# Modulation panels in a new order, context steps at other places, and the last two attentions by pairs of heads

## What was changed

Four things. (1) The order of the modulation panels and of their loads: up to two panels stand behind each of the first projection panels, the others are spread over the stick-breaking and retention steps. (2) The constants and `x` are requested when the eighth 1 MB load has landed, and the table `first` (1 MB) after the first modulation; all three were requested at the start. (3) Ten context steps stand at another point: one leaves layer 0's last expert pass and nine leave layer 1's expert passes; one more is at each router's point b, two more at the seam ln0b, four at ln1b and two at a new point, rms2a. On VectorE and ScalarE the steps of ln0b stand behind the modulation. (4) In the attentions of layers 2 and 3 a turn takes two heads for one block of 128 queries, and their score products alternate between the two halves of the partitions; a turn took one head for two blocks.

```diff
@@ -72,9 +72,10 @@
     return np.concatenate([v[edge - 1] - v[edge] for v in (home, room)])
-CTX_PLAN = {"even": 2, "ln0a": 2, "route0a": 2, "route0b": 3, "ln0b": 2, "ln1a": 2, "route1a": 2, "route1b": 3}
-MOE_PLAN = (("111212111",) * 6 + ("211000000",),
-            ("111111111", "000101010", "111111111", "000101010", "111111111", "000101010", "111111111", "332000000"))
+CTX_PLAN = {"even": 2, "ln0a": 2, "route0a": 2, "route0b": 4, "ln0b": 4, "ln1a": 2, "route1a": 2, "route1b": 4,
+            "ln1b": 4, "rms2a": 2}
+MOE_PLAN = (("111212111",) * 6 + ("111000000",),
+            ("111111111", "000100000", "111111111", "000100000", "111111111", "000100000", "111111111", "221000000"))
 CONST = {}
...
@@ -480,32 +481,38 @@
         ada_jobs(0, 0, 4)
         job("adafin0a", 1)
+        ada_jobs(0, 4, 5)
         for g in range(7):
             job(f"even.{g}", 2 if g in (2, 5) else 4, panel(a["even_w_in"][0], g))
-            ada_jobs(0, 4 + g, 5 + g)
-            if g >= 3:
-                ada_jobs(1, g - 3, g - 2)
-        ada_jobs(0, 11, 12)
-        job("adafin0b", 1)
-        for b in range(2):
-            job(f"sbS{b}", 4)
-            ada_jobs(1, 4 + 3 * b, 6 + 3 * b)
-            job(f"sbR{b}", 4)
-            ada_jobs(1, 6 + 3 * b, 7 + 3 * b)
-            job(f"sbO{b}", 2)
-        job("retS", 4)
+            if g < 4:
+                ada_jobs(0, 5 + 2 * g, min(7 + 2 * g, 12))
+            elif g == 4:
+                job("adafin0b", 1)
+            if g >= 4:
+                ada_jobs(1, 2 * g - 8, 2 * g - 6)
+        job("sbS0", 4)
+        ada_jobs(1, 6, 9)
+        job("sbR0", 4)
+        ada_jobs(1, 9, 10)
+        job("sbO0", 2)
+        job("sbS1", 4)
         ada_jobs(1, 10, 12)
         job("adafin1a", 1)
         job("adafin1b", 1)
+        job("sbR1", 4)
+        ada_jobs(2, 0, 1)
+        job("sbO1", 2)
+        job("retS", 4)
+        ada_jobs(2, 1, 3)
         job("retO", 4)
-        ada_jobs(2, 0, 2)
+        ada_jobs(2, 3, 5)
         job("retM", 2)
-        ada_jobs(2, 2, 4)
         job("adafin2a", 1)
+        ada_jobs(2, 5, 7)
         job("retV", 2)
-        ada_jobs(2, 4, 8)
+        ada_jobs(2, 7, 9)
         ctx_jobs("even")
-        ada_jobs(2, 8, 12)
+        ada_jobs(2, 9, 12)
         job("out0.0", 4, panel(a["even_w_out"][0], 0))
         job("adafin2b", 1)
         job("out0.1", 4, panel(a["even_w_out"][0], 1))
...
@@ -552,13 +559,14 @@
         job("ln1b", 2)
         ctx_jobs("ln1b")
-        assert not todo, todo
-        x_banks(ALL_BANKS)
         for L in (2, 3):
             w_in = a["swa_w_qkv_2"][0] if L == 2 else a["na_w_qkv_2"][0]
             w_o = a["swa_w_o_2"][0] if L == 2 else a["na_w_o_2"][0]
             job(f"rms{L}a", 1)
             if L == 2:
+                ctx_jobs("rms2a")
+                assert not todo, todo
+                x_banks(ALL_BANKS)
                 steps2 = []
...
@@ -590,7 +598,7 @@
             down_jobs(L)
-        SEQ = [(h, qb) for h in range(HQ) for qb in range(2)]
+        SEQ = [(2 * (n // 2) + d, n % 2) for n in range(HQ) for d in range(2)]
         SB0 = {2: DIFF_HEADS, 3: DIFF_HEADS + len(SEQ)}
         NB = {2: 0, 3: 10}
         RMS_N = {2: (5, 6), 3: (7, 8)}
...
@@ -951,7 +959,7 @@
                 ada(0, 0, 4)
                 pe.wait_ge(const_in, 16)
                 ada_sums(0, "a")
-                pe.wait_ge(first_in, 32)
+                ada(0, 4, 5)
                 pe.wait_ge(u_act, 4)
                 pe.wait_ge(u_dve, 4)
                 rhs = lambda k: u[:, 0, k]
...
@@ -960,11 +968,12 @@
                         project_tokens(f"even.{g}", 1, 0, 512)
                     else:
                         project(f"even.{g}", rhs, S)
-                    ada(0, 4 + g, 5 + g)
-                    if g >= 3:
-                        ada(1, g - 3, g - 2)
-                ada(0, 11, 12)
-                ada_sums(0, "b")
+                    if g < 4:
+                        ada(0, 5 + 2 * g, min(7 + 2 * g, 12))
+                    elif g == 4:
+                        ada_sums(0, "b")
+                    if g >= 4:
+                        ada(1, 2 * g - 8, 2 * g - 6)
                 for b in range(2):
                     for i in range(4):
                         h = 4 * b + i
...
@@ -1246,24 +1260,29 @@
             def attention(L):
                 for n in range(HQ + 3):
                     if n < HQ:
-                        d, kv = n % 2, n // 4
-                        at = slice(64 * d, 64 * d + 64)
-                        if L == 2:
-                            q = wq[at, n // 2]
-                            own = (kx if kv % 2 == d else kxs)[at, kv // 2]
-                            far = (ck if kv % 2 == d else cks)[at, kv // 2]
-                        else:
-                            q, own, far = nq[at, n // 2], nk[at, n // 2], nkc[at, n // 2]
-                        for qb in range(2):
-                            one_tile(T(f"aS{L}.{n}", qb), lambda o: [
-                                (o[:, 0:S], q[:, P * qb:P * qb + P], own),
-                                (o[:, S:2 * S], q[:, P * qb:P * qb + P], far)])
+                        tiles = [T(f"aS{L}.{n}", d) for d in range(2)]
+                        for t in tiles:
+                            open_tile(t)
+                        for far in range(2):
+                            for d in range(2):
+                                at = slice(64 * d, 64 * d + 64)
+                                kv = n // 2 // 2
+                                if L == 2:
+                                    q = wq[at, n // 2]
+                                    own, kept = (kx, ck) if kv % 2 == d else (kxs, cks)
+                                    keys = (kept if far else own)[at, kv // 2]
+                                else:
+                                    q, keys = nq[at, n // 2], (nkc if far else nk)[at, n // 2]
+                                qb = n % 2
+                                r = mm(B(tiles[d])[:, S * far:S * far + S], q[:, P * qb:P * qb + P], keys)
+                                if far:
+                                    r.then_inc(filled[bank_of[tiles[d]]], 1)
                     if 2 <= n < HQ + 2:
                         v = n - 2
-                        for qb in range(2):
-                            t = T(f"aT{L}.{v}", qb)
-                            z = zbuf[L][(2 * v + qb) % 6]
-                            pe.wait_ge(soft_p, SB0[L] + 2 * v + qb + 1)
+                        for d in range(2):
+                            t = T(f"aT{L}.{v}", d)
+                            z = zbuf[L][(2 * v + d) % 6]
+                            pe.wait_ge(soft_p, SB0[L] + 2 * v + d + 1)
                             o = open_tile(t)
                             for kb in range(4):
                                 r = pe.transpose(o[:, P * kb:P * kb + P], z[:, P * kb:P * kb + P], ident)
...
@@ -1311,6 +1330,8 @@
             def second(L):
                 rms_sums(f"rms{L}a", RMS_N[L][0])
+                if L == 2:
+                    ctx("rms2a")
                 ru = u_in(U_N[L][0])
                 if L == 2:
                     for g in range(3):
...
@@ -1536,6 +1558,7 @@
             def odd():
                 modulate(1, 0)
+                ctx("ln0b")
                 for g in range(2):
                     for i in range(4):
                         t = 4 * g + i
...
@@ -1608,7 +1631,8 @@
                 with act.Fori(0, n) as i:
                     one_pass(i + PASSES[l], lambda at: None)
                 layer_norm(f"ln{l}b", 2, l)
-                ctx(f"ln{l}b")
+                if l:
+                    ctx("ln1b")
             def rms(L, half, name):
                 if half == 0 and L == 2:
...
@@ -1706,13 +1731,13 @@
                     copy_tile(GU(L, n), hidden[:, n], S, ACT.Silu)
             act.dma_start(cols[:, :], a["cols"]).then_inc(cols_in, 16)
-            act.dma_start(const[:, :], a["const"]).then_inc(const_in, 16)
-            act.dma_start(x, a["x"]).then_inc(first_in, 16)
-            act.dma_start(first, a["first"]).then_inc(first_in, 16)
             act.wait_ge(cols_in, 16)
             f(cond[:, :], cols[:, 0:24], ACT.Silu).then_inc(cond_done, 1)
+            act.wait_ge(loaded[loads[7][0]], 16)
+            act.dma_start(const[:, :], a["const"]).then_inc(const_in, 16)
+            act.dma_start(x, a["x"]).then_inc(x_in, 16)
             act.wait_ge(const_in, 16)
-            act.wait_ge(first_in, 32)
+            act.wait_ge(x_in, 16)
             even()
             experts(0)
             odd()
...
@@ -1892,22 +1917,20 @@
                 step(ts(tiny[:, 8:9], C("swa_gq"), 0.125, None, ALU.mult))
                 step(ts(tiny[:, 9:10], C("na_gq"), 0.125, None, ALU.mult))
                 dve.wait_ge(const_in, 16)
-                dve.wait_ge(first_in, 32)
+                dve.wait_ge(x_in, 16)
                 modulate(0, 0)
-                ada(0, 4, 5)
+                ada(0, 4, 7)
```

(56 more changed lines are left out.)

## The program it belongs to

```python
for l in range(DEPTH):                                   # block one
    mod = (cond @ w_ada[l] + b_ada[l])[:, None, :]
    sh1, sc1, g1, sh2, sc2, g2 = jnp.split(mod, 6, axis=-1)
    u = x * (1.0 + sc1) + sh1
    ...                                                  # even: stick-breaking + retention; odd: differential
    x = layer_norm(alpha * x + (1.0 + g1) * mix, ln1_g[l], ln1_b[l])
    u = x * (1.0 + sc2) + sh2
    f = hierarchical_moe(u, ...)                         # 32 experts, top 2 of one group
    x = layer_norm(alpha * x + (1.0 + g2) * f, ln2_g[l], ln2_b[l])
for i in range(DEPTH):                                   # block two; hc is the context stream, 256 tokens
    a = modulate(h, g_mix[i], sh1, sc1)
    ac = modulate(hc, g_mix[i], sh1c, sc1c)
    y, yc = swa_mixer(...) if i == 0 else na_mixer(...)  # softmax over [own keys, context keys]
    h = h + gt1 * y
    h = h + gt2 * swiglu(modulate(h, g_ffn[i], sh2, sc2), w_gate_up[i], w_down[i])
    if i == 0:
        hc = hc + gt1c * yc
        hc = hc + gt2c * swiglu(modulate(hc, g_ffn[i], sh2c, sc2c), w_gate_up[i], w_down[i])
```

## The kernel as it stood

| what | before |
|---|---|
| time, median of 3 runs (lowest to highest) | 2567.42 us (2562.49 to 2575.24) |
| the profiled execution: its time, its span | 2564.78 us, 2563.0 us |
| TensorE matmuls busy | 2256.5 us (88%) |
| VectorE, ScalarE busy | 753.7 us (29%), 456.2 us (18%) |
| DMA | 675.08 MB, mean 263 GB/s |
| chain that ended last | PE 69%, DMA 16%, VectorE 10% |
| TensorE's waits for expert weights, for modulation panels | 105.5 us in 36, 27.8 us in 7 |
| context products with the context as moving operand (70 tiles, 1120 matmul records) | 256.3 us |

### Profiler output for the unedited kernel

How to read it: one execution, slowest core, us unless ns; L and a number is a source line. 1 busy time by engine, 2 the same in 40 slices (tenths; PEclk the granted TensorE clock), 3 DMA queues, 4 the chain that set the end, 5 groups by cost and what they waited for, 6 DMA issues and landing times.

```text
span 2563.0 us, 29352 instructions
## 1 busy us (share of the span) xinstructions
PE 2256.5 (88%) x11792; PEld 1578.4 (62%) x11792; DVE 753.7 (29%) x1897; ACT 456.2 (18%) x1141; POOL 27.8 (1%) x43
## 2 busy tenths in 40 slices
PE   5987897898997599888989898679999999889999
PEld 3654763455664284675555454257688888568888
DVE  1136245322111114561112231147510013761000
ACT  1012113312000022120000221034510011441000
POOL 0000000000000000000000000000000000110000
PEclk9999989999998899899999999888999999899999
DMA  9799379999999946439797999941133443203430
GB/s 398 312 389 366 148 293 421 394 422 415 422 421 412 421 171 250 177 153 421 293 422 294 388 384 404 421 174 66 38 131 140 164 148 126 90 20 131 164 115 17
DMA packets 94052, 675.08 MB, mean 263 GB/s; under 512 B 10832, under 2 KB 10992, under 8 KB 12384
## 3 DMA queue, kind: packets, MB, share of 16 engines
q1 hardware_dynamic: 91296, 664.84, 64.0%
q0 software_dynamic: 2048, 5.21, 0.8%
q10 hardware_dynamic: 576, 3.17, 0.3%
HBM read 672.13 MB, written 1.05 MB: 263 GB/s over the span
## 4 chain that ended last, share of the span: by engine, by line
PE 69%; DMA 16%; DVE 10%; ACT 2%; issue 2%; SPq 1%; DVEq 0%; ACTq 0%
PE bank L763 68%; DMA ring<-in_moe_w 14%; DMA ring<-in_w_ada 1%; DVE work L2335 1%; DMA ring<-in_even_w_out 1%; DVE tiny L2323 1%; DVE work L1860 1%; DVE scratch L1860 1%; ACT work L1384 1%; DVE work L2346 1%; PE bank L1269 1%; ACT u L1384 1%; ACT res L1384 1%; ACT scratch L1384 0%; SPq L695 0%
## 5 line engine op out<-in xcount | busy, mean ns | idle before, releaser
L763 PE MATMUL bank<-u,ring 128*128 128x256 f32 x2912 | 651.6, 386 | 33.7 <-ACT u L1384 22.1
L763 PEld LDWEIGHTS bank<-u,ring 128*128 128x128 f32 x2912 | 562.8, 194 | 122.2 <-issue 32.7
L763 PE MATMUL bank<-ring,work 128*32 128x512 f32 (+2 forms) x2880 | 411.2, 658 | 117.3 <-DMA ring<-in_moe_w 105.5
L763 PEld LDWEIGHTS bank<-ring,work 128*32 128x32 f32 (+2 forms) x2880 | 119.6, 123 | 363.8 <-issue 358.8
L763 PE MATMUL bank<-scratch,ring 128*128 128x256 f32 x1120 | 256.3, 383 | 0.3 <-issue 0.3
L1384 ACT ACTIVATE work<-bank 128x256 f32<-128x256 f32 (+2 forms) x144 | 70.1, 487 | 1028.5 <-PE bank L763 797.9
L763 PEld LDWEIGHTS bank<-scratch,ring 128*128 128x128 f32 x1120 | 209.6, 191 | 56.6 <-issue 28.9
L763 PE MATMUL bank<-work 128*128 128x128 f32 (+4 forms) x1120 | 206.4, 339 | 23.8 <-ACT work L1384 8.0
L763 PEld LDWEIGHTS bank<-work 128*128 128x128 f32 (+2 forms) x1120 | 166.5, 199 | 59.3 <-issue 23.2
L763 PE MATMUL bank<-work,ring 128*128 128x256 f32 x704 | 152.4, 379 | 2.6 <-DVE work L2369 2.6
L763 PEld LDWEIGHTS bank<-work,ring 128*128 128x128 f32 x704 | 133.6, 190 | 21.4 <-issue 3.3
(11 more groups left out here) (240 smaller groups left out, 1707.2 us busy)
## 6 DMA issues: line engine op xcount, KB each, us to landing
ring<-in_moe_w SPq DMA_DIRECT2D x360, 1024.0 KB, 16.1
ring<-in_w_ada SPq DMA_DIRECT2D x96, 1024.0 KB, 11.2
ring<-in_w_gate_up SPq DMA_DIRECT2D x44, 1024.0 KB, 6.9
ring<-in_w_down SPq DMA_DIRECT2D x23, 1024.0 KB, 5.0
ring<-in_ctx_gate_up SPq DMA_DIRECT2D x22, 1024.0 KB, 14.2
ring<-in_even_w_in SPq DMA_DIRECT2D x14, 1024.0 KB, 11.0
ring<-in_odd_w_in SPq DMA_DIRECT2D x12, 1024.0 KB, 20.1
ring<-in_na_w_qkv SPq DMA_DIRECT2D x12, 1024.0 KB, 4.9
```

Of the source, the lines that this page charges most:

```text
L763: return pe.matmul(o, l, r, start=start, stop=stop, skip_group_check=True)
```

## A guess before measuring

The prediction took the limit to change by stage: TensorE, loads or VectorE. Its terms, 9 (opening) + 16 (layer 1's experts) - 9 (seams) + 5 (attentions), gave about 21 us less, 2546 us, range 2526 to 2568.

## Timing with the edit

Run time stayed within half a per cent, down by 0.49%.

The changed kernel took 2555.03 us (median of 8 runs, 2548.25 to 2558.52), the kernel before 2569.01 us in the same comparison: ratio 0.9951, 95% interval 0.9938 to 0.9964, about 14 us less. That is 0.49% (0.36 to 0.62%). The profiled execution took 2550.6 us, span 2548.8 us. Busy times hardly moved; only TensorE's fell, by 24 us.

The account below looks back on a forecast made before the run.

Parts of the forecast that it names:

- a gain of over 0.5%: Whole kernel: faster by over 0.5%, chance 0.67; within 0.5% had 0.24 and slower 0.09.
- 9 us for the opening: Opening stage: panels drawn into the TensorE-limited stretch, where DMA has room, and later requests save 9 us in all.
- the later requests: Opening stage: asking for 1 MB less before the first modulation saves about 3 us at 348 GB/s.
- 16 us less in layer 1's experts: Layer 1's expert passes: fewer context steps save 5 us for each of two pairs, about 6 us in load-bound last passes.
- the prediction's own case for the other side: First modulation 10 us later, layer 1's shorter passes only wait for weights, seam costs 9 us or more: about 2582 us.
- The seams: Router points and ln0b fill idle time; from 1678 to 1701 us six steps, 22 us against 14 idle, lose 9 us.
- The attentions: Last two attentions: alternating halves shorten TensorE's scores, but VectorE is nearly seamless; 2.5 us less each, 5 us.

## Afterwards

### Why the prediction was right in direction and in range, and where its sum failed

The measured gain is the opening's: with the order of the modulation panels and the first loads changed alone the kernel took 2552.5 us against 2565.5 (ratio 0.9954), as little as the whole change (0.9951, 14 us less). The other parts nearly cancel: the context steps moved alone cost 7 us (1.0033), the attentions alone gain 4.7 us (0.9983). The three ratios multiply to 0.9970, above the 0.9951 of the whole but not beyond what their intervals allow together; where the rest lies stays open. Putting the steps back into the changed kernel gave 0.9939, not apart from 0.9951. The forecast called a gain of over 0.5% the likeliest case; the measured 0.49% (0.36 to 0.62%) doesn't settle it.

- **The prediction took 9 us for the opening: right mechanism, too small.** It was 13 us. While TensorE was the limit (39 to 161 us) the DMA had room. Two panels behind each early projection raised its rate there from 347 to about 385 GB/s, so 6.3 MB more were in by 208 us: 15 us of the DMA's full rate, which the end of the stage no longer had to wait for. The part of the term that counted the later requests (3 us for 1 MB less ahead of the first modulation) was too large: the modulation began at 38.9 us, not earlier than the 37.25 before, since `x` took 13.15 us to land among the ring's loads; with all requests back at the start it began at 39.1 us, and the first layer norm came 0.7 to 2.6 us later than with the late requests (one run). The Trainium skill, DMA: Bandwidth & Descriptors, Issuing engines are not separate DMA queues, says that transfers of all issuing engines share the same 16 DMA engines; the 13.15 us of `x`, issued by ScalarE beside SyncE's ring, agree with it.
- **The step that failed: 16 us less in layer 1's experts.** The experts gained 2.6 us in the changed kernel's trace and 2.8 with the steps moved alone; four traces with the context steps at their old points spread by 6 us, so the gain is 2 to 9 us. The prediction took 10 us for two pairs of passes (a one-expert pass and the four-expert pass behind it), by TensorE's work, and 6 us for the end, by its loads. The end did give it: the third pair and the last two passes came out 7.7 us shorter. The two pairs did not: one took 3.1 us more, the other 1.7 us less, much as the prediction's own case for the other side had it, in which the shorter passes only wait for their weights. (The first pass took 91.2 us instead of 87.5, but traces with the steps at their old points have up to 90.7.) Their one-expert passes got shorter by 2.5 us each, but the first pair's four-expert pass (pass 2 of layer 1) took 69.9 us instead of 64.3, and 68.5 to 69.9 in three traces with the steps at their new points. One cause is shown: two context steps share one slot of the ring, and with the new counts the step ahead of phase 0 became the first of its pair. So the slot, and the loads behind it in order, waited for a step behind phase 0, and the DMA's rate was missing for 25 us in all around the start of pass 2 instead of 19. One step of the pair moved ahead of phase 0 in three passes, with the same loads and the same work, took 6.3 us off these three passes and brought the whole kernel from 0.9951 to 0.9906 of the time before, about 11 us. A second part goes with TensorE's clock: behind the longer waits the last 112 products of pass 2 ran at a granted clock of 0.86 instead of 1.00 and took 20.5 us instead of 17.8, and the moved step left that as it was. Even with it the first pair took 109.4 us, as before, so the forecast gain of this pair was not there to be had by this repair alone.
- **The seams: 9 us lost forecast, 8.2 us measured, in another division.** That the sum is so near is luck. The prediction had ln0b free and 9 us lost at ln1b and rms2a. Ln0b lost 4.4 us and ln1b with rms2a 3.8 us. At ln0b the wait held two steps already; four steps of about 3.7 us are longer than the normalisation on ScalarE and VectorE (8.8 us before). At ln1b the four steps cost 8.0 us, but behind them 4.2 us came back, which the prediction had put at nothing: TensorE no longer waited there at a granted clock of 0.68 to 0.81, and the first 32 products of layer 2's projection took 7.07 us at 1.00 instead of 9.78.
- **The attentions: 5 us forecast, 4.7 us measured** (3.7 us in the trace; interval 1.5 to 7.4). The score products took half the time, 18.1 us instead of 36.0 in layer 2's attention. That VectorE leaves little to gain held for the later turns: they stayed at 4.1 to 4.4 us, and TensorE's wait for VectorE rose from 1.8 to 14.3 us in layer 2. The gain came from the first turns, which the prediction didn't single out: there TensorE was busy for all of 12 us at a granted clock of 0.50, and the first product with the values now comes 3.4 to 4.4 us sooner in layer 2 and some 2.3 us in layer 3. In layer 2 later turns at a granted clock of 0.70, 5.6 us each, took most of it back in four of five traces.

So the forecast of 21 us was too large by 7, and it came near by luck: the opening, 4 us better than forecast, made up for part of what the experts did not give.

### What to carry to other kernels

Where one stage is held by compute and a later one by loads, put the load-heavy, compute-light work into the first; its worth is the bytes brought forward divided by the full rate. With a ring that is filled in order, ask for every slot which step frees it and what waits behind it: filler work that shares a slot across a phase boundary can cost more than the work it spares. Filler at a seam is free only up to the length of the wait, but within it, it can keep the engine's clock up (1.00 instead of 0.68 to 0.81 at rms2a). An engine made faster beside the one that sets the turn gets waits instead of time; it gains where it sets the turn itself.

### What the runs showed of the hardware

A pair of passes with fewer loads and less work took longer (112.3 us instead of 109.1) with the DMA's share lower, at 0.73 and 0.83: a full ring shows as a stretch of 0 GB/s, not as a busy engine. TensorE's granted clock averaged 0.70 over a turn right after one in which it had been busy 2.31 of 4.20 us, and stood at 1.00 again in the next; eight value products of the slow turn took 1.93 us, where eight took 1.08 us in the kernel before. After another turn, with 2.29 of 4.40 us busy, it stayed at 1.00. Over layer 2's attention the mean granted clock was 0.85 to 0.90 in five traces with the pairs of heads and 0.87 before, where 12 us of work without a gap ran at 0.50.
